# Shallower prefetch for the last sixteen weight loads, and two cache-copy pieces issued later

**Profile.** How to read it: one execution, slowest core, us unless ns; L and a number is a source line. 1 busy time by engine, 2 the same in 40 slices (tenths; PEclk the granted TensorE clock), 3 DMA queues, 4 the chain that set the end, 5 groups by cost and what they waited for, 6 DMA issues and landing times.

```text
span 834.6 us, 6208 instructions; the slowest of 8 cores (827.6 to 834.6 us)
## 1 busy us (share of the span) xinstructions
PE 686.0 (82%) x2772; PEld 247.3 (30%) x2772; DVE 58.6 (7%) x167; ACT 39.9 (5%) x78; POOL 48.8 (6%) x106
## 2 busy tenths in 40 slices
PE   2999999995999999996878977777776777676765
PEld 0233333331344458332322222222222223222221
DVE  0010000010005210000020000000000000000002
ACT  0002000000002100000101100000000000000000
POOL 2038000000003010000000000000000000000000
PEclk9999999998899876997987878787799899989898
DMA  8999999999999999999999999999999999999995
GB/s 251 326 330 347 338 343 338 284 311 302 336 258 320 327 279 344 313 311 317 340 340 346 342 346 343 346 343 345 343 342 342 346 342 344 343 342 343 346 319 151
DMA packets 31222, 270.57 MB, mean 324 GB/s; under 512 B 8084, under 2 KB 10287, under 8 KB 14664
## 3 DMA queue, kind: packets, MB, share of 16 engines
q1 hardware_dynamic: 22972, 256.29, 92.3%
q0 software_dynamic: 3968, 12.30, 4.4%
q10 hardware_dynamic: 4256, 1.59, 1.2%
HBM read 264.23 MB, written 11.98 MB: 331 GB/s over the span
## 4 chain that ended last, share of the span: by engine, by line
DMA 54%; PE 44%; DVE 1%; issue 0%; SPq 0%
PE bank L809 43%; DMA raw<-in_w_f 38%; DMA raw<-in_w_pairs 9%; DMA raw<-in_w_out 4%; DMA raw<-in_w_f_tail 3%; PE bank L812 1%; DVE KT L702 0%; DVE Y L793 0%; DVE SA L686 0%; DVE U L786 0%; DVE STATS L775 0%; SPq L380 0%; DVE KT L701 0%; DVE VAR L782 0%; DVE MV L777 0%
## 5 line engine op out<-in xcount | busy, mean ns | idle before, releaser
L809 PE MATMUL bank<-raw,X1T 128*64 128x512 f32 x704 | 199.0, 718 | 57.3 <-DMA raw<-in_w_f 57.3
L809 PE MATMUL bank<-raw,XA 128*64 128x512 f32 (+3 forms) x480 | 165.6, 570 | 17.2 <-DMA raw<-in_w_pairs 17.2
L809 PE MATMUL bank<-raw,XQ 128*64 128x512 f32 x416 | 134.9, 660 | 11.6 <-DMA raw<-in_w_pairs 11.6
L809 PE MATMUL bank<-raw,HT 128*64 128x512 f32 x352 | 90.5, 658 | 35.1 <-DMA raw<-in_w_f 34.9
L809 PEld LDWEIGHTS bank<-raw,X1T 128*64 128x64 f32 x704 | 54.4, 160 | 192.3 <-issue 103.7
L809 PEld LDWEIGHTS bank<-raw,XA 128*64 128x64 f32 (+1 forms) x480 | 56.3, 159 | 116.3 <-issue 96.4
L809 PEld LDWEIGHTS bank<-raw,HT 128*64 128x64 f32 x352 | 30.4, 150 | 94.2 <-issue 91.6
L809 PEld LDWEIGHTS bank<-raw,XQ 128*64 128x64 f32 x416 | 33.4, 150 | 75.2 <-issue 59.8
L809 PE MATMUL bank<-raw,MIXT 128*64 128x512 f32 x128 | 33.4, 667 | 11.3 <-DMA raw<-in_w_out 11.3
L809 PE MATMUL bank<-raw,OAT 128*64 128x512 f32 x64 | 28.3, 594 | 0.0
L802 DVE TENSOR_TENSOR HP<-bank,SG 128x256 f32<-128x256 f32 x11 | 4.7, 425 | 265.6 <-ACT SG L569 265.6
(11 more groups left out here) (197 smaller groups left out, 241.1 us busy)
## 6 DMA issues: line engine op xcount, KB each, us to landing
raw<-in_w_f SPq DMA_DIRECT2D x64, 2048.0 KB, 32.6
raw<-in_w_pairs SPq DMA_DIRECT2D x20, 2048.0 KB, 25.9
raw<-in_w_gates SPq DMA_DIRECT2D x16, 2048.0 KB, 29.6
raw<-in_w_out SPq DMA_DIRECT2D x8, 2048.0 KB, 33.9
raw<-in_w_merge SPq DMA_DIRECT2D x6, 2048.0 KB, 26.5
raw<-in_w_kvqa SPq DMA_DIRECT2D x4, 1536.0 KB, 34.9
out_new_c<-in_c POOLq DMA_DIRECT2D x12, 384.0 KB, 8.7
raw<-in_c SPq DMA_DIRECT2D x4, 896.0 KB, 25.6
```

The costliest lines, as they stand in the source:

```text
L809: return nc.tensor.matmul(out, lhsT, rhs, start=start, stop=stop, **kw)
```

**Old kernel.**

| | before |
|---|---|
| time, median of 3 (lowest to highest) | 836.65 us (835.67 to 837.03) |
| the profiled execution: its own time | 836.4 us |
| its span on the slowest core (all cores) | 834.6 us (827.6 to 834.6) |
| TensorE matmuls busy | 686.0 us (82%) |
| VectorE, ScalarE, GpSimd busy | 58.6, 39.9, 48.8 us |
| moved by DMA | 270.57 MB, mean 324 GB/s |
| chain that ended last | DMA 54%, TensorE 44% |

**Computes.**

```python
def merge_and_ffn(x, oa, ob, ga, gb, w_oa, w_ob, w_out, ln1_g, ln1_b, w_ffn_in, w_ffn_out, ln2_g, ln2_b):
    ...
    mix = (jax.nn.sigmoid(ga) * pa + jax.nn.sigmoid(gb) * pb) @ w_out
    h = layer_norm(ALPHA * x + mix, ln1_g, ln1_b)
    gate, up = jnp.split(h @ w_ffn_in, 2, axis=-1)
    f = (jax.nn.silu(gate) * up) @ w_ffn_out
    return layer_norm(ALPHA * h + f, ln2_g, ln2_b)
```

**Patch.** The last sixteen loads (109 to 124) wait for `chunk_used` to reach c - 3. Before, they waited for c - 5. And in the list of copy times the entries 20 and 24 are taken out, and 39 and 40 put in; there are still 14 pieces, in the same order.

```diff
@@ -97,6 +97,9 @@
 FREED = list(range(CHUNKS - RING))
 for c in (C_VALUES, C_KEYS):
     FREED.insert(c + 2, FREED.pop(c))
+
+NEAR = 3
+C_NEAR = CHUNKS - 16
 SLOT = list(range(RING))
@@ -119,7 +122,7 @@
-SHIFT_AT = (16, 18, 20, 22, 24, 26, 28, 30, 35, 37, 42, 44, 46, 48)
+SHIFT_AT = (16, 18, 22, 26, 28, 30, 35, 37, 39, 40, 42, 44, 46, 48)
@@ -380,7 +383,7 @@
                 if c >= RING:
                     last = FREED[c - RING]
-                    sp.wait_ge(chunk_used, last + 1)
+                    sp.wait_ge(chunk_used, last + 1 if c < C_NEAR else c - NEAR)
                     if last in (C_KEYS, C_VALUES):
                         sp.wait_ge(kept_out[int(last == C_VALUES)], 64)
```

**Estimate beforehand.** The prediction took the kernel as bound by its DMA engines from 360 us to the end; -0.5 us (moved copies) and -1 us (late engines) were to turn 836.65 into about 835.3 us, range 831.0 to 838.3.

**Effect.** Change in run time: +0.42%.

The changed kernel took 839.84 us (median of 13 runs, 837.77 to 846.51), the kernel before beside it on the same chip 837.04 us. The ratio is 1.0042, with a 95% interval of 1.0026 to 1.0058: slower by about 3.5 us. The profiled execution took 838.51 us, its slowest core 836.7 us from first to last instruction (834.6 before).

What follows compares the result with a forecast made beforehand.

Steps and rivals of the forecast that it cites:

- at least two whole chunks, 12.2 us, still stand in front of a new load: Last sixteen loads: three chunks ahead keep late engines from running dry; landing takes some 20 us instead of 33.
- Giving the late engines more: Last 20 us of the stream: idling early engines helps late ones, returning a fifth of 4.8 us lost, 1 us.
- The two terms of the forecast: Whole kernel: -0.5 us from the moved copies and -1 us from late engines, said to give about 835.3 us.
- The moved copies: From 180 to 220 us to near 340 to 360 us: 2.3 us DMA time out, about 2.3 back, net 0 to -1.
- The step that bytes are only moved in time: Whole kernel: bytes neither appear nor vanish; only their order and the queue's depth change; the two copies total 0.79 MB.
- The way to the other side: Stream's end: engines ahead empty, late ones gain nothing, queue too short: 6 us, 842.5 us; slower by over 0.2%: 0.16.
- a later hiccup: Late in the stream, a hiccup finds too short a queue, costing one third of a chunk three times, 6 us.

**Why the prediction was wrong.**

I had forecast 835.3 us, within 831.0 to 838.3. The changed kernel took 839.84 us, 1.0042 (1.0026 to 1.0058) of the kernel before. The main cause is the wait in front of the last five loads. With that wait alone put back to its old form, everything else of the change kept, the ratio was 0.9992 (0.9975 to 1.0008). With that wait alone in the old kernel it was 1.0020 (1.0008 to 1.0032), and made one chunk stricter 1.0051 (1.0034 to 1.0069). These ratios come from three separate comparisons, each with the kernel before beside it: the whole change ran in the first, the wait alone in the second, the other two in the third.

**The step that failed: "at least two whole chunks, 12.2 us, still stand in front of a new load".** I had forecast that a queue of three chunks never lets the engines run dry, and priced a chunk as 2.1 MB. That holds for the first eleven of the sixteen loads: they landed after about 20 us instead of 33, as forecast, and limiting these alone measured 1.0007 (0.9988 to 1.0026). But the last five chunks are three of 1 MB and two of 0.5 MB, and a limit counted in chunks shrinks with them. In front of the last load stand then 1 + 1 + 0.5 MB, by my estimate 7.6 us at the 344 GB/s of the profile before, less what has landed of them; with five ahead it was 5.8 MB, 16.8 us. The profile before said so in a row that I did not use: the tail loads took 22.4 and 13.7 us to land, against 33.0 us of the full ones. After the change they took 10.8 and 6.6 us.

**What it does to the end.** Over eight cores the issue of the last load was done at 815.4 us on the mean, 809.4 us before. On the slowest core it was held back until TensorE had used up a chunk at 817.3 us, landed 8.40 us later, and TensorE stood idle for 3.71 us before its last chunk; before the change no core had a wait before that chunk. Meanwhile 10 of a core's 16 DMA engines, on the mean, fell idle and were filled again before the stream's end, against 2 before (one execution each). The granted clock fell at 824.3 us, within this wait, and the last four matmuls took 1.98 us at 0.50, the lower level of 1.2 GHz; the last sixteen of the kernel before took 3.84 us at 1.00, or 0.96 us for four. That is another 1.0 us on this core.

**A second part of the same delay.** 0.5 MB are 1.5 us at 344 GB/s, yet the load took 8.40 us. It wasn't alone: the packets of weights that started after its issue hold 1.08 MB, 3.1 us at that rate. The last cache copies are issued by ScalarE when the load third from the end has landed, at 819.26 us here, 1.9 us after the last load was issued. Their first packets ran up to 4.0 us ahead of the last weights' landing (0.8 us at most before). The queues of the stretch from 820 to 824 us show packets of both, those of the copies (q10) and those of the weights (q1), with their number, MB and share:

```profile
q10 hardware_dynamic: 26, 0.47, 60.8%
q1 hardware_dynamic: 116, 0.42, 52.9%
```

Together they are the share of 1.14 in the second line below. That it is over 1 says nothing by itself, as a packet's whole time is counted where it starts; the kernel before has 1.08 between 824 and 828 us with the copies alone.

```profile
816.00:820.00 4.00, 3.75 (x19) 1.17 (x17) 0.70 (x1) 0.00 (x0) 0.00 (x0) 1.00 0.65 219
820.00:824.00 4.00, 2.08 (x10) 0.43 (x6) 0.00 (x0) 1.49 (x2) 0.00 (x0) 1.00 1.14 222
824.00:828.00 4.00, 1.98 (x4) 0.29 (x4) 0.19 (x1) 0.00 (x0) 0.00 (x0) 0.53 0.87 243
```

The Trainium skill, page "DMA: Bandwidth & Descriptors", section "Queues, rings and completion order", says that each DMA engine takes turns between the queues it has work for, packet by packet. Packets of both queues between 820 and 824 us (0.47 and 0.42 MB) agree with that. In the three cores where the copies started 2.6 us or more before the last weights had landed, the last load took 7.1 to 8.4 us and TensorE waited 1.18 to 3.71 us for it; in the other five it took 4.8 to 5.7 us, with waits of 0.44 us at most. That points to the copies, but a load that is late for another reason meets more of them too. How much of the 8.40 us they cost was not tried by itself.

**Giving the late engines more (forecast -1 us).** I had hoped that shortening the lead of the engines that run ahead would speed up those behind. Limiting the eleven full loads alone shows no such gain (1.0007), nor does the whole change with the tail put back (0.9992, an interval that would hold 1 us, 0.0012, but does not show it). The term was also mis-read. The share of 0.76 in the last 20 us before the change is that of the slowest core, the lowest of eight (0.76 to 0.97, mean 0.87). And on that core it is not only unevenness: the last load was issued at 812.85 us, the engines had begun to run dry by then, and they filled up again after it:

```profile
813.00:814.00 1.00, 0.00 (x0) 0.00 (x0) 0.00 (x0) 0.00 (x0) 0.00 (x0) 1.00 0.39 164
815.00:816.00 1.00, 1.00 (x8) 0.45 (x6) 0.00 (x0) 0.00 (x0) 0.00 (x0) 1.00 0.93 385
```

So on this core the queue ran short already with five ahead, and the trace spoke against a shorter one. The two terms of the forecast, -0.5 and -1 us, also give 835.15 and not 835.3 us, a slip of 0.15 us.

**The moved copies (forecast 0 to -1 us).** Two copies of 384 KB were taken out of 180 to 220 us and put back near 340 to 360 us. Alone they measured 1.0013 (0.9995 to 1.0030). The step that bytes are only moved in time fits the profiles of the whole change: as a mean of eight cores, TensorE was busy 0.9 and 1.8 us longer in the two stretches of 180 to 220 us and 3.6 us less in 340 to 360 us. The DMA share of 0.98 that I had taken for 340 to 360 us was that of the slowest core; the mean of eight was 0.94 before and 0.98 after. That idle DMA time was filled, yet no gain in time was measured.

**The way to the other side.** I had named a queue that runs too short as the strongest way to a slower kernel, with 842.5 us, but as an accident, "a later hiccup". It was no accident. In all eight cores 4.7 to 15.2 engines ran dry and were filled again, in five of them TensorE waited 0.3 us or more for the last chunk, and the short queue was to be computed from the sizes of the last five chunks. That is why its chance of 0.16 was too small. Its price of 6 us was too high: the loss was about 3.5 us.

**What stays open.** The wait of the five alone gave 1.0020, only about half of the 1.0042 of the whole change, though putting it back left no loss. The limit on all sixteen loads without the moved copies measured 1.0069 (1.0046 to 1.0093), more than its two parts, 1.0007 and 1.0020. I can't explain this gap. The holes of this kernel were about as many (13 engines) as those of the five alone (11). Whether the limit on the earlier loads makes the hole in the tail costlier was not settled, nor why the whole change lost less than the limit alone; the whole change was not timed beside the parts.

**What to carry to other kernels.**

A prefetch depth that is counted in buffers is a depth in time only as long as the buffers are equally full: where the last transfers are cut small, recount the queue in bytes and microseconds at the last issue, against the compute time that releases it. In this kernel, whose end is set by a stream of loads, no gain was measured from issuing the last loads later (1.0007 for the full ones, 1.0020 for the small ones), so they are best issued as soon as a buffer is free. And in the profile, read the time from issue to landing for every size of load, above all for the last ones: it says how much queue there is to lose.

**What the runs showed of the hardware.**

The 16 DMA engines of a core do not finish together. On core 7 of the kernel before, the issue of the last load was done at 811.8 us and its last packet ended at 823.0 us; the share fell to 0.34 with all loads issued, and no engine was filled again:

```profile
812.00:816.00 4.00, 2.44 (x12) 1.10 (x14) 0.00 (x0) 0.00 (x0) 0.00 (x0) 1.00 0.92 363
816.00:820.00 4.00, 4.00 (x20) 1.53 (x18) 0.00 (x0) 0.00 (x0) 0.00 (x0) 1.00 0.34 136
```

A shorter queue for the eleven full loads did not even this out: the last 6.3 MB landed in 21.9 us, against 21.5 us before. I had also not expected how much one kernel's time differs between comparisons: the kernel before took 848.3 us on chip 0, 840.6 us on chip 14 and 837.0 us in the first comparison. These 11 us are three times the loss that was measured, so that only runs side by side could tell these kernels apart.
